# A two-layer decoder with mixture of experts: gate-up weights loaded as whole matrices, and another order of the loads between the layers

### Which function is being tuned?

```python
# 256 tokens, D = 1024, 2 layers, 64 experts of width 256, 6 of them per token, all float32
for l in range(2):
    mod = silu(c) @ ada_w[l] + ada_b[l]              # six parts: shift, scale, gate, twice
    sh1, sc1, g1, sh2, sc2, g2 = split(mod, 6)
    if l == 1:
        k, v = shared_kv(x, ...)                     # kv_ada_w, kv_w_down, kv_w_uk, kv_w_uv
    h = rms_norm(x, norm1_g[l]) * (1 + sc1) + sh1
    y = dilated_attention(h) if l == 0 else mla_attention(h, k, v, w_dq, w_uq, w_o)
    x = x + g1 * y
    h = rms_norm(x, norm2_g[l]) * (1 + sc2) + sh2
    x = x + g2 * moe_ffn(h, ...)
# moe_ffn: sum over the 6 chosen experts of weight * ((silu(h @ Wg) * (h @ Wu)) @ Wd), plus one shared expert
# moe_w_gate_up: (2, 64, 1024, 512), 2 MB an expert; moe_w_down: (2, 64, 256, 1024), 1 MB an expert
```

### What was edited?

From pass 5 to pass 20 of the 22 (counted from 0) a gate-up matrix is loaded by one DMA of 2 MB into two neighbouring places. The places are numbered anew so that 14 of them are seven contiguous pairs: four in the gate-up buffers, one in `w_gu_x`, one in the down buffers, and one made of `xn` and `hT`, which become one tile. A pair is taken when both of its places are free. A whole load has one semaphore increment, waited for at the first half; the place of the pair is given back after the second half is read.

Between the layers the chunks of the modulation are issued in the order 1, 2, (`kvd` 0), (`kvd` 1), 3, 6, 7, 0, (`dq`), and then 4, 5 after the experts' result, where it was 0, 1, 2, (`kvd` 0), (`kvd` 1), 3, (`dq`), and then 4, 5, 6, 7. TensorE takes its three chunks in the order 1, 2, 0.

```diff
+WHOLE, WHOLE_FROM = 2, 5
 def weight_items(p):
     js = positions(p)
+    if WHOLE_FROM <= p < NP - 1:
+        return [("gu", j, WHOLE) for j in js] + [("dn", j, 0) for j in js]
     return [("gu", j, half) for half in range(2) for j in js] + [("dn", j, 0) for j in js]
...
-ROWS_UNIT, RING_UNIT = 18, 13
-ROUTER_UNIT = 17
+ROWS_UNIT, RING_UNIT = 18, 17
+ROUTER_UNIT, HT_UNIT, SECOND_UNIT = 16, 13, 15
+PAIRS = 7
...
+def units_of(item, unit):
+    u = unit[item]
+    return (u, u + 1) if item[0] == "gu" and item[2] == WHOLE else (u,)
...
         for item in loads[-1]:
-            i = min(range(len(free)), key=lambda i: free[i])
-            _, u = free.pop(i)
+            if item[0] == "gu" and item[2] == WHOLE:
+                u = min(range(0, 2 * PAIRS, 2), key=lambda u: (max(free[u], free[u + 1]), u))
+            elif WHOLE_FROM <= p < NP - 1:
+                u = min(free, key=lambda u: (free[u], u < 2 * PAIRS, u))
+            else:
+                u = min(free, key=lambda u: (free[u], u))
             unit[item] = u
-            users.setdefault(u, []).append(item)
-            free.append((turn_read(item), u))
+            for v in units_of(item, unit):
+                users.setdefault(v, []).append(item)
+                free[v] = turn_read(item)
+            signals.setdefault(u, []).append(item)
...
-        xn = sb("xn", [P, NT, D])
-        hT = sb("hT", [P, KT, N])
+        xn_hT = sb("xn_hT", [P, 2, CH])
+        xn = xn_hT[:, 0, :].rearrange("p (t d) -> p t d", t=NT)
+        hT = xn_hT[:, 1, :].rearrange("p (k n) -> p k n", k=KT)
...
+        whole_at = [w.rearrange("p k n -> p (k n)") for w in w_gu_0 + w_gu_1]
+        whole_at += [w_gu_x[:, :, :].rearrange("p h n -> p (h n)"), w_dn_both[:, :, :, :].rearrange("p u f d -> p (u f d)"),
+                     xn_hT[:, :, :].rearrange("p h n -> p (h n)")]
...
-        ADA_4_UNIT = (16, 17, 9, 7, 11, 5, 6, 8)
-        ADA_4_PE, ADA_4_ACC = 3, 4
+        ADA_4_UNIT = (13, 16, 9, 7, 11, 5, 6, 8)
+        ADA_4_ON_PE = (1, 2, 0)
+        ADA_4_PE, ADA_4_ACC = len(ADA_4_ON_PE), 4
...
             def unit_load(l, item, e=None):
                 kind, j, half = item
                 u = UNIT[item]
-                before = USERS[u].index(item) - 1
-                if before >= 0:
-                    wait_read(sp, l, USERS[u][before])
...
+                for v in units_of(item, UNIT):
+                    before = USERS[v].index(item) - 1
+                    if before >= 0:
+                        wait_read(sp, l, USERS[v][before])
...
+                elif kind == "gu" and half == WHOLE:
+                    dst, src = whole_at[u // 2].rearrange("p (k n) -> p k n", k=KT), gu_src[l](e)
...
                 if l == 0:
-                    for k in range(3):
-                        ada_4_load(k)
+                    ada_4_load(1)
+                    ada_4_load(2)
                     unit_ring_load(("kvd", 1, 0))
                     sp.wait_ge(sem("gu_done0"), 2 * (NP - 2))
                     load_chunks([("kvd", 1, 1)])
                     ada_4_load(3)
+                    ada_4_load(6)
+                    ada_4_load(7)
+                    ada_4_load(0)
                     unit_ring_load(("dq", 1, 0))
                     unit_ring_load(("dq", 1, 1))
...
                     ada_4_load(4)
                     ada_4_load(5)
                     load_chunks([("uk", 1, 0)])
-                    ada_4_load(6)
                     for j, u in enumerate(UQ_UNIT):
-                        if j == 2:
-                            ada_4_load(7)
...
             def ada_4_steps():
-                for k in range(ADA_4_PE):
+                for k in ADA_4_ON_PE:
                     wait_between(pe, ADA_4_UNIT[k])
...
                         for j in positions(p):
-                            wait_unit(pe, l, ("gu", j, half))
+                            if half == 0 or gu_item(j, half)[2] != WHOLE:
+                                wait_unit(pe, l, gu_item(j, half))
```

More of the change, by code:

```diff
@@ L142, in turn_read @@
             return turn_of["shared_down"]
-        return turn_of[("gu", PASS_OF[j], half) if kind == "gu" else ("dn", PASS_OF[j])]
+        return turn_of[("gu", PASS_OF[j], min(half, 1)) if kind == "gu" else ("dn", PASS_OF[j])]
     unit = dict(EARLY_UNITS + LATE_UNITS + LAST_UNITS)
     users = {u: [item] for item, u in unit.items()}
-    free = [(turn_read(item), u) for item, u in unit.items() if u != ROWS_UNIT] + [(turn_of["shared_up"], 15), (turn_of["shared_up"], 16),
-                                                                                   (-1, ROUTER_UNIT), (-1, RING_UNIT)]
+    signals = {u: [item] for item, u in unit.items()}
+    free = {u: turn_read(item) for item, u in unit.items() if u != ROWS_UNIT}
+    free.update({SECOND_UNIT: turn_of["shared_up"], HT_UNIT: turn_of["shared_up"], ROUTER_UNIT: -1, RING_UNIT: -1})
     loads = []
@@ L152, in assign_units @@
         for item in loads[-1]:
-            i = min(range(len(free)), key=lambda i: free[i])
-            _, u = free.pop(i)
-            unit[item] = u
-            users.setdefault(u, []).append(item)
-            free.append((turn_read(item), u))
-    return unit, users, loads
-UNIT, USERS, LOADS = assign_units()
+            if item[0] == "gu" and item[2] == WHOLE:
[4 more added lines that the diff above has]
+                u = min(free, key=lambda u: (free[u], u))
+            unit[item] = u
+            for v in units_of(item, unit):
+                users.setdefault(v, []).append(item)
+                free[v] = turn_read(item)
+            signals.setdefault(u, []).append(item)
+    return unit, users, signals, loads
+UNIT, USERS, SIGNALS, LOADS = assign_units()
 CO, _at = {}, 0
@@ L465, in build @@
             unit_at.append(halves + [w_gu_x[:, h, :] for h in range(2)] + [w.rearrange("p f n -> p (f n)") for w in w_dn_0]
-                           + [xn[:, :, :].rearrange("p t n -> p (t n)"), ring[:, free[0], :], ring[:, a, :], ring[:, b, :],
-                              hT[:, :, :].rearrange("p k n -> p (k n)"),
-                              gate_all[:, 0:2, :].rearrange("p a d -> p (a d)"), w_gu_y[:, :]])
+                           + [xn_hT[:, 0, :], xn_hT[:, 1, :], ring[:, a, :], ring[:, b, :],
+                              gate_all[:, 0:2, :].rearrange("p a d -> p (a d)"), ring[:, free[0], :], w_gu_y[:, :]])
             xg.append([ring[:, r, :].rearrange("p (k c) -> p k c", k=KT) for r in free[1:]])
@@ L471, in build @@
                 xg_rings = free[1:]
-                unit_of_ring = {free[0]: 13, a: 14, b: 15}
-        ADA_4_UNIT = (16, 17, 9, 7, 11, 5, 6, 8)
-        ADA_4_PE, ADA_4_ACC = 3, 4
+                unit_of_ring = {free[0]: RING_UNIT, a: 14, b: SECOND_UNIT}
+        ADA_4_UNIT = (13, 16, 9, 7, 11, 5, 6, 8)
+        ADA_4_ON_PE = (1, 2, 0)
+        ADA_4_PE, ADA_4_ACC = len(ADA_4_ON_PE), 4
         ada_4 = [unit_at[1][u] for u in ADA_4_UNIT]
@@ L480, in wait_between, with gu_item @@
         def wait_between(eng, u):
-            eng.wait_ge(sem(f"unit_in{u}"), 16 * (len(USERS[u]) + 1))
+            eng.wait_ge(sem(f"unit_in{u}"), 16 * (len(SIGNALS[u]) + 1))
+        def gu_item(j, half):
+            return ("gu", j, half) if ("gu", j, half) in UNIT else ("gu", j, WHOLE)
         def gu_half(l, j, half):
-            return unit_at[l][UNIT[("gu", j, half)]].rearrange("p (k n) -> p k n", k=KT // 2)
+            item = gu_item(j, half)
+            return unit_at[l][UNIT[item] + (half if item[2] == WHOLE else 0)].rearrange("p (k n) -> p k n", k=KT // 2)
         def down_of(l, item):
@@ L492, in wait_unit @@
             u = UNIT[item]
-            eng.wait_ge(sem(f"unit_in{u}"), 16 * (l * (len(USERS[u]) + (u in ADA_4_UNIT + UQ_UNIT)) + USERS[u].index(item) + 1))
+            eng.wait_ge(sem(f"unit_in{u}"), 16 * (l * (len(SIGNALS[u]) + (u in ADA_4_UNIT + UQ_UNIT)) + SIGNALS[u].index(item) + 1))
         def wait_read(eng, l, item):
@@ L500, in wait_read @@
             elif kind == "gu":
-                eng.wait_ge(sem(f"gu_done{l}"), 2 * PASS_OF[j] + 1 + half)
+                eng.wait_ge(sem(f"gu_done{l}"), 2 * PASS_OF[j] + 1 + min(half, 1))
             else:
@@ L577, in unit_load @@
                 u = UNIT[item]
-                before = USERS[u].index(item) - 1
-                if before >= 0:
-                    wait_read(sp, l, USERS[u][before])
[L581 to L588, removed]
+                for v in units_of(item, UNIT):
+                    before = USERS[v].index(item) - 1
+                    if before >= 0:
+                        wait_read(sp, l, USERS[v][before])
+                    elif v == 12:
+                        sp.wait_ge(sem("xT_ps"), 4 * (2 * l + 2))
+                    elif v == 14:
+                        freed(sp, ("sgu", l, 0))
+                    elif v in (SECOND_UNIT, HT_UNIT):
+                        freed(sp, ("sgu", l, 1))
+                    elif v == ROUTER_UNIT:
```

(9 more changed lines are left out.)

### Where does the old version spend its time?

How to read it: one execution, slowest core, us unless ns; L and a number is a source line. 1 busy time by engine, 2 the same in 40 slices (tenths; PEclk the granted TensorE clock), 3 DMA queues, 4 the chain that set the end, 5 groups by cost and what they waited for, 6 DMA issues and landing times.

```text
span 1263.2 us, 17095 instructions
## 1 busy us (share of the span) xinstructions
PE 1089.7 (86%) x6524; PEld 597.4 (47%) x6524; DVE 505.3 (40%) x1131; ACT 248.6 (20%) x575; POOL 0.4 (0%) x5
## 2 busy tenths in 40 slices
PE   7999999997887878687869999999788797878785
PEld 6887586543333424243326678655333242434332
DVE  3697975334123122212226887533312222312231
ACT  1021722211001111111113472221101111101110
POOL 0000000000000000000000000000000000000000
PEclk9999999999889899999989999999988998989998
DMA  9999999999999999999999927899999999999996
GB/s 346 392 409 414 407 360 362 414 423 422 424 423 423 423 424 422 424 424 424 422 416 392 406 104 276 355 411 423 422 424 424 423 423 424 423 423 424 424 424 279
DMA packets 99289, 502.24 MB, mean 398 GB/s; under 512 B 10985, under 2 KB 35462, under 8 KB 44934
## 3 DMA queue, kind: packets, MB, share of 16 engines
q1 hardware_dynamic: 98742, 500.92, 97.1%
q10 hardware_dynamic: 464, 0.20, 0.1%
HBM read 500.04 MB, written 1.05 MB: 397 GB/s over the span
## 4 chain that ended last, share of the span: by engine, by line
SPq 49%; PE 31%; DMA 9%; DVE 5%; issue 4%; ACT 0%; DVEq 0%
SPq L595 44%; PE bank L779 25%; DMA ring<-in_moe_w_gate_up 4%; SPq L704 3%; PE bank L782 2%; DMA ring<-in_ada_w 2%; DMA w_gu_x<-in_ada_w 2%; DMA ring<-in_moe_w_down 1%; SPq L602 1%; PE bank L906 1%; PE bank L1055 1%; DVE s_sb L1809 1%; PE bank L1264 1%; PE bank L978 1%; DVE s_sb L1803 1%
## 5 line engine op out<-in xcount | busy, mean ns | idle before, releaser
L779 PE MATMUL bank<-w_gu,ring 128*32 128x512 f32 (+1 forms) x1120 | 294.9, 703 | 107.3 <-DMA w_gu<-in_moe_w_gate_up 34.1
L779 PEld LDWEIGHTS bank<-w_gu,ring 128*32 128x32 f32 (+1 forms) x1120 | 77.5, 133 | 273.5 <-issue 273.0
L1963 DVE TENSOR_TENSOR hh<-sg,bank 128x256 f32<-128x256 f32 x44 | 27.3, 621 | 399.2 <-ACT sg L1549 399.2
L779 PE MATMUL bank<-ring 128*32 128x512 f32 (+1 forms) x336 | 169.7, 654 | 10.2 <-DMA gate<-in_moe_w_gate_up 7.8
L779 PE MATMUL bank<-w_gu,hhT 128*32 128x512 f32 (+1 forms) x416 | 138.4, 596 | 7.3 <-DMA ring<-in_moe_w_down 4.9
L779 PE MATMUL bank<-w_dn,ring 128*32 128x512 f32 x240 | 130.1, 792 | 16.5 <-DMA w_dn<-in_moe_w_gate_up 8.2
L779 PE MATMUL bank<-w_gu_x,ring 128*32 128x512 f32 (+1 forms) x272 | 127.0, 669 | 5.5 <-DMA ring<-in_moe_w_gate_up 5.5
L1549 ACT ACTIVATE sg<-bank 128x256 f32<-128x256 f32 x44 | 16.9, 384 | 480.5 <-PE bank L779 480.5
L1980 DVE SCALAR_TENSOR_TENSOR bank<-bank,w_slot,gate 128x512 f32<-128x512 f32 x88 | 66.6, 759 | 97.3 <-PE bank L779 97.2
L779 PE MATMUL bank<-sel,h_hi 128*128 128x256 f32 x352 | 87.8, 290 | 0.0
L1429 ACT ACTIVATE y_hi<-bank 128x512 fp32r<-128x512 f32 x88 | 52.6, 597 | 162.0 <-DVE bank L1980 161.8
(11 more groups left out here) (317 smaller groups left out, 1706.4 us busy)
## 6 DMA issues: line engine op xcount, KB each, us to landing
w_gu<-in_moe_w_gate_up SPq DMA_DIRECT2D x130, 1024.0 KB, 25.5
w_gu<-in_moe_w_down SPq DMA_DIRECT2D x46, 1024.0 KB, 26.4
ring<-in_moe_w_gate_up SPq DMA_DIRECT2D x42, 1024.0 KB, 26.2
ring<-in_ada_w SPq DMA_DIRECT2D x36, 1024.0 KB, 11.6
w_gu_x<-in_moe_w_gate_up SPq DMA_DIRECT2D x30, 1024.0 KB, 26.0
w_dn<-in_moe_w_gate_up SPq DMA_DIRECT2D x28, 1024.0 KB, 26.3
w_gu_x<-in_moe_w_down SPq DMA_DIRECT2D x14, 1024.0 KB, 26.4
w_dn<-in_moe_w_down SPq DMA_DIRECT2D x14, 1024.0 KB, 26.0
```

Of the source, the lines that this page charges most:

```text
L779: return nc.tensor.matmul(o, a, b, start=first, stop=last)
L1963: v.tensor_tensor(hh[:, :].rearrange("s (f p) -> s p f", f=FE // P), sg[:, :].rearrange("s (p f) -> s p f", f=FE // P), bank[b][:, FE:2 * ...
```

### How long did it take before?

| | |
|---|---|
| time, median of 3 runs | 1264.91 us (1264.81 to 1265.73) |
| span of the profiled execution | 1263.2 us |
| TensorE (PE) busy | 1089.7 us (86%) |
| VectorE (DVE) busy | 505.3 us (40%) |
| ScalarE (ACT) busy | 248.6 us (20%) |
| DMA | 99289 packets, 502.24 MB, mean 398 GB/s |
| chain that ended last, by engine | SPq 49%, PE 31%, DMA 9%, DVE 5%, issue 4% |

### What did the forecast say?

The prediction took the weight stream (DMA engines) to bound the expert passes and TensorE the gap between the layers. 1264.9 us less 7.4 for fewer packets plus 10.5 for the late chunk 0 gave 1268.0 us, range 1256 to 1276.

### Did it help?

Slower: a run takes 0.53% more time than it did.

The changed kernel takes 1271.89 us (1271.41 to 1272.17, 4 runs) against 1264.95 us before (4 runs): a ratio of 1.0053, 95% interval 1.0041 to 1.0066. It is 6.9 us slower. The profiled executions have spans of 1269.5 us (after) and 1263.2 us (before), 6.3 us apart.

What follows compares the result with a forecast made beforehand.

Steps and rivals of the forecast that it cites:

- The direction: Whole kernel: slower, 1268.0 us against 1264.9 us; slower by over 0.2% was given 0.48.
- the two terms: Expert passes: 7.4 us off the stream by fewer packets; gap between the layers: TensorE starts some 10.5 us later.
- the net forecast: Whole kernel: 1264.9 - 7.4 + 10.5 = 1268.0 us.
- DMA bounds the expert passes, TensorE the gap: Expert passes: DMA engines full, TensorE waits for weights; between layers: TensorE busy nearly always from 667 us, DMA engines run empty.
- The third chunk that TensorE needs is about 10.5 us later: Gap between layers: chunk 0, now eighth, waits behind 7 MB, about 18 us, where the old third chunk had 3 MB, 7.4 us.
- the line of 19.35 us: Gap between layers, kernel before: read as TensorE waiting 19.35 us for the third modulation chunk, transposes and long matmuls following at once.
- Each packet costs 10.3 ns, and 11,520 fewer give 7.4 us: Expert passes: 90 x 128 packets fewer at 10.3 ns over 16 engines take 7.4 us off, all on the path.
- Whole matrices starve nothing: Expert passes: places are freed later, but some 10 MB (24 us) can still be in flight; nothing added for starving.
- The strongest way to the other side: Gap and expert passes: chunk 0 is not late and the larger packets give their full gain, 1257.5 us.

### Why was the prediction right: a late chunk that costs 11.9 us outweighs 5.7 us from larger loads?

The main cause of the measured 6.9 us is the load of modulation chunk 0 (1 MB of layer 1's modulation matrix), which the change issues eighth between the layers where it was first. TensorE needs it before the transposes of layer 1's first norm, and it waits 10.92 us for it. In this wait its granted clock falls to 0.50, and its work from there to the long matmuls of the next attention takes 1.8 us more. From the last scatter of layer 0's experts (its start at 658.58 and 655.63 us) to the matmuls of 8.60 us in the next attention (680.66 and 689.63 us) the kernel takes 34.00 us instead of 22.08 us. With the new order alone, put into the kernel before, the time rose by 12.2 us, with a wait of 10.35 us; with chunk 0 put back ahead of three other chunks in the changed kernel it fell by 7.6 us, to 1264.32 us.

Against it stands the faster stream: the part up to the end of layer 0's experts is 2.95 us shorter and the part with layer 1's experts 2.71 us, by gate-up matrices that come in one DMA with packets of 16 KB. With the same places but two DMAs a matrix and packets of 8 KB, each of these parts was within 0.6 us of the kernel before. +11.92 - 2.95 - 2.71 = +6.26 us, the difference of the spans.

The direction, the two terms and their signs held, and the time fell in the stated range. But the net forecast was 3.1 us more, and 6.9 us were measured (6.3 us between the profiled executions), over twice as much: the gain was taken 1.7 us too large and the loss 1.4 us too small, both to the same side. The forecast gave 48% to slower, so it did not claim the outcome firmly.

Point by point:

- *DMA bounds the expert passes, TensorE the gap.* It held. The DMA share is 1.01 in 310 to 600 us with either kernel, and the 9 us by which TensorE's long matmuls start later (667.06 to 676.03 us) are all there at the mark of 8.60 us (680.66 to 689.63 us). Later loads don't catch up: between the layers the DMA engines stand idle for about 9 us more, as their share (the number before the last) falls from 0.90 to 0.87. Before, then after:

```profile
600.00:900.00 300.00, 279.21 (x1670) 168.62 (x1671) 157.10 (x405) 91.47 (x234) 0.00 (x0) 0.98 0.90 359
```

```profile
600.00:900.00 300.00, 273.36 (x1654) 165.90 (x1646) 155.90 (x404) 91.11 (x233) 0.00 (x0) 0.97 0.87 344
```

- *The third chunk that TensorE needs is about 10.5 us later.* Counted from the end of layer 0's experts, it was taken up 10.1 us later, and the gap grew by 11.9 us; the 1.8 us between are the lower clock of TensorE behind its wait, a term that the sum lacked. The size was computed by the bytes ahead of the chunk in the queue, and that is what the runs show: with 3 MB moved behind it the wait fell by 7.9 us, where 3 x 2.47 us = 7.4 us were expected (1 MB at 424 GB/s is 2.47 us). The prediction read the line of 19.35 us as TensorE's wait for the old third chunk; it is the time from issue to landing, and TensorE waited 0.81 us. The step stands even so, as a chunk that already came 0.81 us late left no slack. It also passed over one thing: the new place of chunk 0 is free only once the last down matrices are read, so it is issued at 654.7 to 654.9 us whatever its turn. In the changed kernel this cost nothing, as the queue ahead of it was long anyway.
- *Each packet costs 10.3 ns, and 11,520 fewer give 7.4 us.* This is the term that was mis-sized: the gain was 5.7 us. The figure came from two stretches with packets of 8 KB in one and mostly under 2 KB in the other (worked again, their rows give 10.2 ns). It was fitted to all packets, the small ones under 512 B too, and then put on the data packets alone; with all 12,962 it would have given 8.3 us. With only the loads of the gate-up matrices changed, from packets of 16 to 8 and to 4 KB, the cost is 7 to 8 ns for each data packet and 7 ns for each packet of any size, the cost of the additional DMAs counted in.
- *Whole matrices starve nothing.* It held. SP's waits for places, on the line of the expert loads, grew from 129.3 us in 32 waits to 312.0 + 272.7 us in 83 (two lines now), while the DMA share stayed 1.01: they are covered by what is already queued. The waits of SP, kernel after:

```profile
SPq L528 <- PE bank L809: 312.0, 30, 25.0
SPq L625 <- PE bank L809: 272.7, 53, 14.1
```

- *The strongest way to the other side* was that chunk 0 would not be late, for 1257.5 us. It was late. With it issued early the kernel would still not have reached that time: the run with chunk 0 ahead of three others was at 1264.32 us, and its gap still 4.0 us longer than before. There chunk 0 was still 2.2 us later than the old third chunk, and 1.7 us came from VectorE, which waited 7.6 us instead of 5.4 us for chunk 4. The change has put chunks 6 and 7 ahead of that chunk in the queue, which is the likely cause and was not tested.

Not tried: chunk 0 in a place that the experts leave earlier, and chunks 6 and 7 behind chunks 4 and 5, as they were. So it stays open how much of the 5.7 us a gap with no late chunk would keep.

### What carries over to other kernels?

Where one queue is full, the price of a load's place in the order is the bytes ahead of it at the full rate; issue loads by the time at which they are needed, and sort by when their places fall free only those whose reader isn't waiting. Here three chunks of 1 MB ahead of one that TensorE needed were 7.9 us. A forecast of such a wait should look for what the waiting engine does afterwards, here 1.8 us of slower work. Splitting a time at marks that both traces have (end of the first experts, a block of the attention, last matmuls) showed at once that a small net change was one gain of 5.7 us and one loss of 11.9 us, and a run in which a part of the output is missing must not feed a choice such as a router.

### What did the runs show of the hardware?

The stream from HBM pays for its number of packets even when they are large, 7 to 8 ns on a DMA engine for each further data packet, with what each further DMA costs counted in: in 310 to 600 us the rate went 426, 423, 417 GB/s with 16, 8 and 4 KB packets for the gate-up matrices, two thirds of the bytes. The ceiling of 435.2 GB/s which the Trainium skill works out (page "DMA: Bandwidth & Descriptors", section "Where 436 GB/s comes from") is not reached in any of these stretches. The issue engine's own waits were no sign of a starved stream here: on the expert loads they rose from 129.3 to 584.7 us, and the DMA share stayed at 1.01. TensorE's granted clock was 0.50 in 668 to 670 us, at the end of a wait of 10.92 us, and 1.00 in the same stretch of the kernel before, where it worked; the matmuls on one chunk then took 1.88 us instead of 1.04 us. After a wait of 3.04 us they took 1.04 us.
